# Eight tiles of normalised rows ahead of the first heavy projections, and four more chunks of index scores ahead of attention

### What is the reference?

```python
p = project(rmsnorm(xp, norm_w[l]), w_in[l], b_igate[l], b_fgate[l])
att = dsa_prompt(p['q'], p['k'], p['v'], p['qi'], p['ki'], p['wi'])
h_ml, C1, n1, m1 = mlstm_run(p['mq'], p['mk'], p['mv'], p['ig'], p['lf'], zC, zn, zm, ML_CHUNK)
xp = merge(xp, att, p, h_ml, ml_norm_w[l], w_out[l])
...
def indexer_scores(qi, ki, wi):
    s = jax.nn.relu(jnp.einsum('bqhd,bld->bqlh', qi, ki))
    return jnp.einsum('bqlh,bqh->bql', s, wi) * IDX_SCALE
...
_, idx = lax.top_k(scores, topk)
return sparse_attend(qb, gather_rows(k, idx), gather_rows(v, idx), valid)
```

### What does the change do?

In phase 1 x has four buffers for the first nine positions (two lie where W_mq goes later), the big weights are issued later (after the 4th, 6th, 7th and 8th normalised position in place of the 3rd and 4th), and the keys of groups 0 and 1 and the values of tiles 0 to 7 are computed before the first tile's MV, into stores of their own for group 0. The load of norm_w goes ahead of the first x.
In phase 2 one own matmul in place of five goes to each of the first 72 index steps, then 8 to a step, then 9; ScalarE takes five relus of eight there in place of four; 264 index steps in place of 216 come before attention, and the last 24 go to every third step of q = 0. The last select uses a buffer of its own for its counting passes, so that it no longer waits for the end of q = 0 until it writes its mask; the third select waits for 30 weight blocks instead of all 40, and the last ten blocks rotate over three buffers. One of the decodes' key gathers waits for the last mask, and one load of x for the output comes after all keys are turned.

```diff
-            x_in = [sig("x_in0"), sig("x_in1")]
+            x_in = [sig("x_in%d" % n) for n in range(4)]
+            x4 = [xt[:, 0, :], xt[:, 1, :]] + [W_mq[:, 8 * n:8 * n + 8, :].rearrange("p c n -> p (c n)").bitcast(F32) for n in range(2)]
+            kst0 = hn[:].rearrange("p (k a) v -> p k (a v)", k=2)
+            ko0 = HTs[:, 0:4, :].rearrange("p c q -> p (c q)").bitcast(F32).rearrange("p (k t) -> p k t", k=2)
+            vo0 = HTs[:, 4:8, :].rearrange("p c q -> p (c q)").bitcast(F32)
+            vst0 = hraw[:].rearrange("p h v -> p (h v)")[:, 0:512].bitcast(BF16).rearrange("p (r v) -> p r v", r=4)
...
+            def xslot(p):
+                return p % 4 if p < 9 else p % 2
+
+            X_LAST = {p: max([q for q in range(p) if xslot(q) == xslot(p)], default=-1) for p in range(NT + 1)}
+            X_NTH = {p: sum(1 for q in range(p + 1) if xslot(q) == xslot(p)) for p in range(NT + 1)}
+
+            def k_bufs(t):
+                return (kst0, ko0) if t == 0 else (kst, ko)
+
+            def v_bufs(s):
+                return (vst0 if s < 4 else vst)[:, s % 4, :], (vo0 if s < 4 else vo[:])
...
-                out = []
+                out = [("KIG", 0), ("K", 0), ("K", 1)] + [("V", s) for s in range(4)] + [("K", 2), ("K", 3)] + [("V", s) for s in range(4, 8)]
                 for s in range(NT + 1):
                     t, k = s // 4, s % 4
-                    if k == 0:
+                    if k == 0 and t > 0:
                         if s < NT:
-                            out += [("KIG", t), ("K", 2 * t)]
-                        if t > 0:
-                            out.append(("S", t - 1))
-                        if s < NT:
+                            out.append(("KIG", t))
+                            if t > 1:
+                                out.append(("K", 2 * t))
+                        out.append(("S", t - 1))
+                        if 1 < t < NG:
                             out.append(("K", 2 * t + 1))
+                    if 8 <= s < NT:
+                        out.append(("V", s))
                     if s < NT:
-                        out += [("V", s), ("MV", 2 * s)]
+                        out.append(("MV", 2 * s))
...
                     w_in["k"].then_inc(e.dma_start(out=W_k, in_=w_k), 16)
                     w.wait_ge(hbf_w, 2)
                     w_in["v"].then_inc(e.dma_start(out=W_v, in_=w_v), 16)
-                    w.wait_ge(hbf_w, 3)
+                    w.wait_ge(hbf_w, 4)
                     w_in["mv0"].then_inc(e.dma_start(out=W_mv[:, 0, :, :], in_=w_mv[0]), 16)
-                    w.wait_ge(hbf_w, 4)
+                    w.wait_ge(hbf_w, 6)
                     w_in["mv1"].then_inc(e.dma_start(out=W_mv[:, 1, :, :], in_=w_mv[1]), 16)
+                    w.wait_ge(hbf_w, 7)
                     w_in["mk"].then_inc(e.dma_start(out=W_mk[:], in_=w_mk), 16)
+                    w.wait_ge(hbf_w, 8)
                     w_in["mq"].then_inc(e.dma_start(out=W_mq[:], in_=w_mq), 16)
...
+                    gate_rows(0)
+                    turn_decode()
+                    turn(4)
+                    key_rows(0, 0)
+                    turn(5)
+                    key_rows(0, 1)
+                    value_rows(0)
+                    turn(6)
+                    value_rows(1)
+                    turn(7)
+                    value_rows(2)
+                    value_rows(3)
+                    key_rows(1, 0)
+                    key_rows(1, 1)
+                    for s in range(4, 8):
+                        value_rows(s)
                     for s in range(NT + 1):
                         t, k = s // 4, s % 4
                         live = s < NT
-                        if 0 < s and s + 4 < NT:
+                        if s > 4 and s + 4 < NT:
                             turn(s + 4)
-                        if k == 0:
+                        if k == 0 and t > 0:
                             if live:
-                                b = JB[bank(("KIG", t))]
-                                w.wait_ge(hTa, s + 4)
-                                w.wait_ge(hTd, s + 4)
-                                w.wait_ge(w_in["kig"], 16)
-                                kig_mm.then_inc(group_feat(t, b[0:100, :], W_kig, 0, 100))
-                            if t > 0:
-                                own_kt(t - 1)
-                            if live:
-                                b = JB[bank(("K", 2 * t))]
-                                w.wait_ge(w_in["k"], 16)
-                                k_mm.then_inc(group_feat(t, b, W_k, 0, 128))
-                            if t > 0:
-                                own_s(t - 1)
-                            if live:
-                                b = JB[bank(("K", 2 * t + 1))]
-                                k_mm.then_inc(group_feat(t, b, W_k, 128, 256))
-                            if t > 0:
-                                own_h(t - 1)
-                            else:
-                                turn_decode()
-                                turn(4)
-                        if live:
-                            b = JB[bank(("V", s))]
-                            w.wait_ge(w_in["v"], 16)
-                            v_mm.then_inc(tok(s, b[:, 0:256], W_v))
+                                gate_rows(t)
+                            own_kt(t - 1)
+                            if t == 1:
+                                turn(s + 4)
+                            elif live:
+                                key_rows(t, 0)
+                            own_s(t - 1)
+                            if t > 1 and live:
+                                key_rows(t, 1)
+                            own_h(t - 1)
+                        if 8 <= s and live:
+                            value_rows(s)
...
+                    pre(6)
+                    turned(4)
+                    keys_out(0, 0)
+                    pre(7)
+                    turned(5)
+                    keys_out(0, 1)
+                    values_out(0)
+                    pre(8)
+                    turned(6)
+                    values_out(1)
+                    turned(7)
+                    values_out(2)
+                    values_out(3)
+                    keys_out(1, 0)
+                    keys_out(1, 1)
+                    for s in range(4, 8):
+                        values_out(s)
                     for s in range(NT + 1):
                         t, k = s // 4, s % 4
                         live = s < NT
-                        if s + 6 <= NT:
...
                 def on_dve(R):
-                    return R < 72 and R % 2 == 1
+                    return R < 72 and R % 8 in (1, 3, 5)
+
+                RELU_NTH = {}
+                for on in (True, False):
+                    for n, R in enumerate([R for R in range(288) if on_dve(R) == on]):
+                        RELU_NTH[R] = n + 1
+                NIDX = 264
 
                 def pair_bank(R):
-                    return 5 if R < 216 and R % 2 == 1 else 0
+                    return 5 if R < NIDX and R % 2 == 1 else 0
 
                 def relu_done(w, R):
-                    if on_dve(R):
-                        w.wait_ge(relu_d, R // 2 + 1)
-                    else:
-                        w.wait_ge(relu_a, R // 2 + 1 if R < 72 else R - 35)
+                    w.wait_ge(relu_d if on_dve(R) else relu_a, RELU_NTH[R])
...
+                def select(e, w, p, extra, scratch=None, mask_free=None):
                     ia = PAIRS[p][0] + 1
                     A = (acc[:, p % 2, 0:512 * ia], acc[:, p % 2, 512 * ia:4608])
-                    J = (mask_of(p)[:, 0:512 * ia], mask_of(p)[:, 512 * ia:4608])
+                    M = (mask_of(p)[:, 0:512 * ia], mask_of(p)[:, 512 * ia:4608])
+                    J = M if scratch is None else (scratch[:, 0:512 * ia], scratch[:, 512 * ia:4608])
...
+                    if mask_free is not None:
+                        w.wait_ge(*mask_free)
+                    bs.then_inc(e.tensor_scalar(M[0], A[0], TH[:, 0:1], MASKED, op0=ALU.is_lt, op1=ALU.mult))
+                    mk_w.then_inc(e.tensor_scalar(M[1], A[1], TH[:, 1:2], MASKED, op0=ALU.is_lt, op1=ALU.mult))
 
                 if True:
...
                     def own_until(R):
                         if R < 72:
-                            return 5 * (R + 1)
-                        if R < 144:
-                            return 360 + 8 * (R - 71)
-                        return min(NOWN_MM, 936 + 10 * (R - 143))
+                            return R + 1
+                        if R < 216:
+                            return 72 + 8 * (R - 71)
+                        return min(NOWN_MM, 1224 + 9 * (R - 215))
+
+                    def wu_slot(u):
+                        return u % NWU if u < 30 else 3 + u % 3
+
+                    WU_LAST = {u: max([v for v in range(u) if wu_slot(v) == wu_slot(u)], default=-1) for u in range(40)}
```

(156 more changed lines are left out.)

48 lines of the change are left out of this document (20 added, 28 removed).

### What did one profiled run look like?

One profiled execution on the slowest core, in us unless ns is written; L12 is line 12 of the kernel. 1 busy time (PEld: TensorE's weight loads), 2 busy tenths in 40 slices (PEclk: granted clock), 3 DMA queues, 4 the chain that ended last, 5 costly groups with the idle time before them and its releaser, 6 DMA issues.

```text
span 1728.4 us, 27094 instructions; the slowest of 8 cores (1709.2 to 1728.4 us)
## 1 busy us (share of the span) xinstructions
PE 1494.0 (86%) x9549; PEld 760.8 (44%) x9549; DVE 983.3 (57%) x1481; ACT 759.4 (44%) x1250; POOL 184.2 (11%) x186
## 2 busy tenths in 40 slices
PE   1389999999999999699999999958889999955787
PEld 1245555555555555364444445512224345522333
DVE  2153443544445432234579899788889954548734
ACT  2233333424333320104566766658876777610222
POOL 1000000000000000000000132200030210114430
PEclk9789999999999999799999999969999999967799
DMA  8962222132222113542224445150017203291282
GB/s 194 192 160 52 71 76 84 52 112 59 91 69 67 46 27 113 98 74 50 49 50 84 85 101 110 44 153 1 1 28 119 50 1 76 88 212 44 72 209 100
DMA packets 71365, 145.35 MB, mean 84 GB/s; under 512 B 29961, under 2 KB 47529, under 8 KB 62134
## 3 DMA queue, kind: packets, MB, share of 16 engines
q1 hardware_dynamic: 59474, 93.62, 18.0%
q0 software_dynamic: 11760, 50.01, 17.7%
HBM read 163.41 MB, written 30.20 MB: 112 GB/s over the span
## 4 chain that ended last, share of the span: by engine, by line
PE 45%; ACT 5%; DMA 3%; DVE 3%; issue 2%; POOL 0%; ACTq 0%; DVEq 0%; POOLq 0%; SPq 0%
PE ps L1160 17%; PE ps L1725 6%; PE ps L992 5%; PE ps L1313 3%; PE ps L1322 3%; PE ps L1323 3%; ACT ar L1014 3%; PE ps L1314 3%; PE ps L1005 2%; DMA big<-xk 2%; DMA big<-scr_a 1%; PE ps L1292 1%; PE ps L1171 1%; DVE sw L2039 1%; DVE ar L2019 0%
## 5 line engine op out<-in xcount | busy, mean ns | idle before, releaser
L1014 ACT ACTIVATE ar<-ps 128x1024 bf16<-128x1024 f32 x252 | 257.1, 1024 | 193.0 <-PE ps L992 190.8
L1160 PE MATMUL ps<-big 128*128 128x352 bf16 (+1 forms) x1920 | 315.5, 309 | 0.1
L497 PE MATMUL ps<-W_mv,hT 128*128 128x512 bf16 x1024 | 244.1, 394 | 0.0
L1160 PEld LDWEIGHTS ps<-big 128*128 128x128 bf16 x1920 | 170.1, 97 | 129.7 <-issue 57.8
L1361 ACT ACTIVATE ar<-ps 128x512 bf16<-128x512 f32 x288 | 171.6, 598 | 82.2 <-PE ps L1314 76.2
L1063 DVE TENSOR_SCALAR_CACHE_REDUCE ar<-ar,TH 128x4096 bf16<-128x4096 f32 (+2 forms) x54 | 203.4, 3766 | 4.6
L497 PEld LDWEIGHTS ps<-W_mv,hT 128*128 128x128 bf16 x1024 | 103.3, 101 | 116.9 <-issue 16.9
L992 PE MATMUL ps<-KIT,ar 64*128 64x512 bf16 x576 | 114.0, 392 | 23.8 <-ACT ar L1014 22.6
L1313 PE MATMUL ps<-QT,big 128*128 128x512 bf16 x288 | 111.3, 386 | 18.6 <-DMA big<-scr_a 13.9
L792 DVE SCALAR_TENSOR_TENSOR big<-big,ssq 128x2048 bf16<-128x2048 f32 (+1 forms) x33 | 77.4, 2345 | 76.6 <-ACT ssq L676 63.8
L1322 PE MATMUL ps<-ar,big 128*128 128x512 bf16 x288 | 110.1, 382 | 11.1 <-ACT ar L1368 11.0
(11 more groups left out here) (408 smaller groups left out, 1995.6 us busy)
## 6 DMA issues: line engine op xcount, KB each, us to landing
big<-xk SPq DMA_DIRECT2D x34, 1024.0 KB, 7.7
big<-w_own POOLq DMA_DIRECT2D x40, 512.0 KB, 5.3
big<-w_out POOLq DMA_DIRECT2D x3, 2048.0 KB, 38.7
W_mv<-w_mv POOLq DMA_DIRECT2D x2, 2048.0 KB, 22.5
scr_h<-hT SPq DMA_DIRECT2D x8, 512.0 KB, 5.3
big<-scr_h SPq DMA_DIRECT2D x4, 1024.0 KB, 11.5
ar<-scr_m SPq DMA_DIRECT2D x16, 256.0 KB, 4.3
scr_m<-ar SPq DMA_DIRECT2D x16, 256.0 KB, 2.9
```

Of the source, the lines that this page charges most:

```text
L497: ins = e.matmul(out, lhsT=hT[:, c, hslot(s), :], rhs=wt[:, c, :], start=(c == 0), stop=(c == NCH - 1))
L1014: relu_a.then_inc(e.activation(Rb[:, R % 8, :, :], PS[:, b:b + 2, :], AF.Relu))
L1160: ins = e.matmul(bank_of(job)[:, 0:n], lhsT=Wu[:, u % NWU, c, :], rhs=hT2[:, c, t0:t0 + n], start=(c == 0), stop=(c == NCH - 1))
```

### How fast was the old version?

| | before |
|---|---|
| median of 3 runs | 1720.31 us |
| the profiled execution | 1730.02 us, span of its slowest core 1728.4 us |
| spans of the eight cores | 1709.2 to 1728.4 us |
| granted TensorE clock, mean | 0.944 to 0.950 of full speed |
| busy: TensorE, VectorE, ScalarE, GpSimd | 1494.0, 983.3, 759.4, 184.2 us |
| DMA | 145.35 MB, mean 84 GB/s |

### Did it help?

The kernel now needs 1.5% more time.

The changed kernel takes 1750.78 us (median of 4 runs, 1746.52 to 1751.58), the kernel before beside it 1719.74 us (4 runs). The ratio is 1.0153, 95% interval 1.0111 to 1.0195: slower by 1.5%, 31 us, where 1682 us was forecast. The profiled execution took 1751.42 us, the span of its slowest core (core 1) is 1749.9 us, and the eight spans lie between 1715.8 and 1749.9 us. Some executions of a kernel fall into a slower state, in which the cores of a die show a lower clock, and all times and ratios here are of the other executions alone.

The account below looks back on a forecast made before the run. Bounds taken: DMA for the first 90 us or so, TensorE in the own stage, ScalarE in the first attention pair. Sum: -30 +27 +6 -45 +5 = -37 us, so 1682 us, range 1654 to 1708.

Parts of the forecast that it names:

- The start, forecast 30 us faster: Start of the kernel: moved work fills TensorE's waits for rows and gates, 30 us less, and the gain lasts.
- the 27 us of keys, values and turns: Start: one group's keys, seven tiles' values and three tiles' turns, about 27 us, put into TensorE's waits.
- The own stage, forecast 33 us longer: Own projections with index scores: 27 us for added index steps and 6 us for relus holding TensorE.
- The 48 index steps moved in: Own stage, TensorE full: 48 steps of four matmuls at 0.14 us each come ahead of attention, 27 us more.
- The thin first 72 steps: Own stage: with fewer own matmuls, relus of 1.02 us on ScalarE may hold TensorE for 6 us.
- Attention, forecast 45 us shorter: First attention pair, limited by ScalarE: 1.8 us a step becomes 1.2, so 72 steps fall from 131 to 86 us.
- The last mask: Selections start about 40 us earlier, so the last mask comes just as the fourth attention pair needs it.
- The rival that I gave for the slow side: Start gains nothing, third selection delays the last mask by 25 us: 1735 us; chance of slower 0.04.
- The tail, forecast 5 us longer: End of the kernel: a later load of x may cost 5 us.

Follow-up runs that it names:

- the kernel with three own matmuls a step: Changed kernel with gates ahead of weight waits and x loaded early, plus three own matmuls in each of the first 72 index steps: 1706.5 us, ratio 0.9899.

### Why was the prediction wrong?

The forecast was 1682 us, 37 us faster; the kernel came out 31 us slower. The main cause is the second part of the change: the stage of own projections and index scores grew by 62 us, from 396.7 to 458.6 us, where 33 us were forecast, and attention gave only 47 us back. The kernel before with that part alone took 1750.1 us, ratio 1.0156 (1.0122 to 1.0191), and with the start part alone 1715.7 us, ratio 0.9973 (0.9946 to 0.9999). Inside the second part two side effects make the loss. Moving GpSimd's gates ahead of its waits for weights took the changed kernel from ratio 1.0153 to 1.0037 (1727.8 us); loading a tile of x for the output at its old place took it to 1.0070 (1729.6 us); both together to 0.9951 (0.9924 to 0.9977, 1714.3 us), which is faster than the kernel before. What then still lacks to 1682 us is for the most part the start, which gave some 5 us in place of 30, and the thinned index steps, which cost some 23 us in place of 6.

**The start, forecast 30 us faster: some 5 us.** The step that failed was to take all of the wait for rows and gates as room for the 27 us of keys, values and turns, and to let the gain last. The wait behind the gates (15.8 to 17.0 us) went, as foreseen. Of the wait for rows, 37.9 to 43.0 us on the eight cores stood ahead of the turns of the first four tiles, and as gates and keys take a group of four tiles at once, nothing that was moved could go there: 39.9 to 42.4 us of it are still there. With the start part alone TensorE waits 50.9 us in the first 100 us in place of 69.8, so 19 us were won. They did not last: from 100 to 700 us it waits 45 us in place of 29, at the group boundaries for Cst, Kp, Sm, hn and KpT. The moved keys and values had been filler there. That their absence opens these waits is read from the two orders and traces; no run put them back alone. Over the first 700 us 4 us of waiting are saved, and the time with the start part alone is 5 us shorter.

The rows of the later tiles did come sooner, as forecast: on core 1 the squares of the last four of the first eight tiles began at 64.4, 80.1, 103.6 and 112.2 us before and at 49.1, 59.5, 67.9 and 83.9 us after. But before, TensorE began the heavy projections with five tiles at hand (at 91.3 to 96.9 us on the eight cores), and now it waits for eight tiles first (97.3 to 109.6 us). Two cores pay for it. On core 1 the eighth tile's load went out at 50.4 us and its square began at 83.9 us, 33 us later (23 us on core 0), with three 2 MB weight loads issued from 47.4 to 65.2 us beside it; core 7 had the like. These two cores ended phase 1 at 716.0 and 717.6 us, the other six at 703.8 to 709.8 us. By the Trainium skill, page "DMA: Bandwidth & Descriptors", section "Queues, rings and completion order", each DMA engine serves its queues in turn, packet by packet. The load of 33 us beside weights on another queue, where the median of such loads over the whole kernel is 6.9 us, agrees with that.

**The own stage, forecast 33 us longer: 62 us.** The 48 index steps moved in were priced about right (27 us in the forecast; 22 us by 0.46 us a step, which is 0.32 us between the starts of two index matmuls and the next own one, and a quarter of 0.55 us for the sums). The thin first 72 steps were priced at 6 us, by the length of a relu alone. What binds them is the round trip: there are two pairs of banks, each used by two matmuls and a relu of 1.0 us (ScalarE) or 1.2 us (VectorE) and free again only when the relu is done, and TensorE waited 37 times for a relu in them, before never. A step took 0.97 us (69.5 us for 72 on core 1), while own and index work together need about 0.62 us. Before, with TensorE full, the 72 steps took 92.5 us. With 288 own matmuls of 0.16 us fewer they should have come down to some 47 us, so 23 us are lost in place of 6. With 144 own matmuls more there, the 72 steps took 73.8 us, 4.3 us more in place of 23, so there were gaps to fill. The last 17 us were not in the sum at all. The diff put GpSimd's wait for a free weight buffer ahead of a gate that was already due, and gave the last ten blocks three buffers in place of six. I had read that as a change of prefetch, not as an order in which ScalarE's stage buffers come free. With the order mended, three buffers kept, the stage took 441.7 us.

**Attention, forecast 45 us shorter: 47 us.** This step held: in the first pair ScalarE had been the limit, and with an index step on every third step TensorE's 1.1 us a step is left (1.2 forecast). On core 0 TensorE had waited there 19.5 us for relus, in 53 pieces, and no longer does.

**The last mask.** It was forecast to come just in time, because the selections start earlier. They start 33 us earlier (852.5 us in place of 885.4, on core 0), but the second half of the last mask is written 5 us later (from 1410.9 us, before 1405.7), as the third selection waits for scores that come with the first attention pair: VectorE waits 53 us for such sums from 1110 to 1300 us, before 17 us. It still costs attention nothing. The rival that I gave for the slow side, a start that gains nothing and a last mask late by 25 us, had the start nearly right and the mask's delay in kind but not in size or cost, and names neither of the two side effects that the runs showed.

**The tail, forecast 5 us longer: 8 us on the mean, 13 us on the longest of the eight.** The mechanism was right, and the size was off because I priced a mean. The moved load puts 1 MB directly ahead of the load that VectorE needs, at the moment when the state and the output weights are fetched too. That second load took 18.3 to 45.0 us on the eight cores (mean 33.7), before 12.9 to 33.2 us (mean 21.3). The time is that of the slowest core. With the moved load back at its old place the other took 11.0 to 27.6 us, all tails were 211 to 216 us, and the ratio to the kernel before fell from 1.0153 to 1.0070.

### What carries over to other kernels?

When a diff reorders the queue of a side engine, follow each of its waits to what stands behind it and who waits for that; here a gate of 2 us held back behind a weight wait cost 17 us on TensorE, though GpSimd was busy for a tenth of the time. Work moved into an idle stretch is worth the wait that it removes at both ends: ask first which part of the stretch it can reach (here nothing could go ahead of the fourth tile), and look for what it had covered where it came from. A step whose buffers go through another engine has a floor by its round trip, so thin it only as far as that floor, and a load that the slowest core waits for is priced by its worst landing, not by its mean.

### What did the runs show of the hardware?

The same 1 MB load of x landed 12.9 to 33.2 us after its issue on the eight cores of the kernel before, 18.3 to 45.0 us after it with another load of x issued late, directly ahead, and 11.0 to 27.6 us with that load at its old place. On core 1 of all three the DMA engines were near full meanwhile (eight or nine tenths in most slices of the stretch). So at such a point the order of issue decides which consumer waits, and a load that is not urgent hurts an urgent one behind it.

In the kernel with three own matmuls a step TensorE waited 4.8 us for a score bank, up to 1133 us on core 1, and the granted clock from 1135 to 1160 us was 0.84 of full; without that wait it was 1.00. The thinned index steps ran at 0.50 of full (1.2 GHz) on core 1 from 787 to 793 us and at 1.00 on core 4, and the 72 steps took 69.5 and 68.2 us, so little of their length hangs on the clock.
